# Slot and weight rows side by side in free PSUM banks, waits for their copies inside the first expert step, embedding scaled by GpSimd

### What does this kernel compute?

```python
def hier_moe(h, w_rg, b_rg, w_re, b_re, w1, w3, w2):
    ...   # each token gets two experts of its best group, with weights w
    combine = jnp.sum(jax.nn.one_hot(e_id, N_EXPERTS, dtype=jnp.float32) * w[..., None], axis=1).astype(h.dtype)
    out = jnp.zeros_like(t)
    for e in range(N_EXPERTS):
        act = jax.nn.silu(t @ w1[e]) * (t @ w3[e])
        out = out + (combine[:, e:e + 1] * act) @ w2[e]
    return out.reshape(bsz, L, D)

def decoder_layer(...):
    ...
    x = x + hier_moe(rmsnorm(x, lw['g_ffn']), ...)
    e = rmsnorm(p.astype(x.dtype) @ lw['w_ple_proj'], lw['g_ple'])
    x = x + jax.nn.sigmoid(rmsnorm(x, lw['g_ple_gate']) @ lw['w_ple_gate']) * e
```

### What was edited?

The slot rows go to banks 4 and 7, the weight rows to the banks of the first two gathers (`X0[1]` and `X0[0]`, banks 5 and 1), as soon as ScalarE has copied those gathers out. ScalarE copies the weight rows between the embedding's Ln and its Exp. TensorE enters the loop when the step list (`steps`) is there, and waits for the row copies in the first step, after the third of eight weight chunks, ahead of the first put-back. The embedding's scaling is split: GpSimd multiplies by the norm `rs2`, counted by a new semaphore `e_norm`, and VectorE multiplies by the gain in `gate_out` at the end, where a tensor_tensor becomes a scalar_tensor_tensor. VectorE matches the slots of the second half turn before it waits for the weight rows.

```diff
--- before.py
+++ after.py
@@ -413,10 +413,10 @@
         pe_mid = Steps(sem("pe_mid"), ["st", "pT", "route"] + [f"ht{i}" for i in range(4)] + ["cum", "ht4", "ht5"]
                        + [f"e{j}" for j in range(8)] + ["erms", "rows", "wrow"])
         act_mid = Steps(sem("act_mid"), ["sqf0", "sqf1", "st"] + [f"sqf{j}" for j in range(2, 6)] + ["pT", "sqf6", "sqf7", "rsq"]
-                        + [f"hi{i}" for i in range(4)] + ["exp", "hi4", "hi5"] + [f"e{j}" for j in range(8)] + ["ers", "wrow"])
+                        + [f"hi{i}" for i in range(4)] + ["exp", "hi4", "hi5"] + [f"e{j}" for j in range(8)] + ["erl", "wrow", "ers"])
         dve_mid = Steps(sem("dve_mid"), [n for j in range(8) for n in (f"x2_{j}", f"xf{j}", f"acc{j - 1}") if n != "acc-1"]
                         + ["acc7", "rsF", "M", "dsub", "pick0", "wAB", "steps", "rows"])
-        e_sum = sem("e_sum")
+        e_sum, e_norm = sem("e_sum"), sem("e_norm")
         tok_f32, tok_lo = sem("tok_f32"), sem("tok_lo")
         accf = back[0][:]
         acce = Gs[:, 0:T]
@@ -702,6 +702,9 @@
                     pool.wait_ge(e_sum, j)
                 ins = eng.tensor_copy(acce, sq[:, 0, :]) if j == 0 else eng.tensor_tensor(acce, acce, sq[:, j, :], ALU.add)
                 ins.then_inc(e_sum, 1)
+            pool.wait_ge(act_mid.sem, act_mid.at("ers"))
+            for k in range(KC):
+                eng.tensor_tensor(eT[:, k, :], eT[:, k, :], rs2, ALU.mult).then_inc(e_norm, 1)
 
 
         @block.scalar
@@ -945,11 +948,11 @@
             for i in range(BT):
                 x_out(i, i + 1, X0[i], xq[0])
             act.wait_ge(pe_mid.sem, pe_mid.at("erms"))
-            ch(act_f(rs2, bank[6][:, 0:T], ACT.Ln, bias=EPS, scale=1.0 / D))
+            ch.step(act_f(rs2, bank[6][:, 0:T], ACT.Ln, bias=EPS, scale=1.0 / D), act_mid, "erl")
+            act.wait_ge(pe_mid.sem, pe_mid.at("wrow"))
+            ch(act_f(WABrow[:, 0, :], X0[1][:, 0:T], ACT.Copy))
+            ch.step(act_f(WABrow[:, 1, :], X0[0][:, 0:T], ACT.Copy), act_mid, "wrow")
             ch.step(act_f(rs2, rs2, ACT.Exp, scale=-0.5), act_mid, "ers")
-            act.wait_ge(pe_mid.sem, pe_mid.at("wrow"))
-            ch(act_f(WABrow[:, 0, :], bank[7][:, 0:T], ACT.Copy))
-            ch.step(act_f(WABrow[:, 1, :], bank[6][:, 0:T], ACT.Copy), act_mid, "wrow")
             ch(act_f(sg_T[:, 0, 0:1], WABrow[:, 0, 0:1], ACT.Silu))
             act.wait_ge(dve_mid.sem, dve_mid.at("steps"))
             n_loops = act.value_load(steps[0:1, NE + XSTEPS:NE + XSTEPS + 1], min_val=2, max_val=3)
@@ -1366,17 +1369,13 @@
             ch.step(v.tensor_scalar(steps[:, NE + XSTEPS:NE + XSTEPS + 1], r_xe[0:1, NE - 1:NE], 1.0, float(NE // LS), ALU.min, ALU.add), dve_mid, "steps")
             ch(v.tensor_copy(rowid[:], cst[:, K_ROW:K_ROW + 1]))
             dve.wait_ge(pe_mid.sem, pe_mid.at("rows"))
-            ch(v.tensor_copy(ABrow[:, 0, :], bank[2][:, 0:T]))
-            ch.step(v.tensor_copy(ABrow[:, 1, :], bank[4][:, 0:T]), dve_mid, "rows")
+            ch(v.tensor_copy(ABrow[:, 0, :], bank[4][:, 0:T]))
+            ch.step(v.tensor_copy(ABrow[:, 1, :], bank[7][:, 0:T]), dve_mid, "rows")
             n_loops = dve.value_load(steps[0:1, NE + XSTEPS:NE + XSTEPS + 1], min_val=2, max_val=3)
             dve.sem_inc(cmb_done.sem, 4)
-            dve.wait_ge(act_mid.sem, act_mid.at("ers"))
-            for k in range(KC):
-                ch(v.scalar_tensor_tensor(out=eT[:, k, :], in0=eT[:, k, :], scalar=par[:, C_GPLE + k:C_GPLE + k + 1],
-                                          in1=rs2, op0=ALU.mult, op1=ALU.mult))
-            dve.wait_ge(act_mid.sem, act_mid.at("wrow"))
             dve.wait_ge(gathered.sem, BT)
             match_slots(lambda ins: ch.tell(ins, picked, 1))
+            dve.wait_ge(act_mid.sem, act_mid.at("wrow"))
             with dve.Fori(0, n_loops) as q:
                 ch.enter(q, 3 * LS + 6 * 2)
                 for j in range(LS):
@@ -1417,7 +1416,9 @@
 
             def gate_out(j):
                 dve.wait_ge(act_end.sem, act_end.at(f"sig{j}"))
-                ch(v.tensor_tensor(sgu, sg[j % 2], eT[:, j, :], ALU.mult))
+                dve.wait_ge(e_norm, j + 1)
+                ch(v.scalar_tensor_tensor(out=sgu, in0=sg[j % 2], scalar=par[:, C_GPLE + j:C_GPLE + j + 1], in1=eT[:, j, :],
+                                          op0=ALU.mult, op1=ALU.mult))
                 ch.step(v.tensor_tensor(xT[:, j, :], xT[:, j, :], sgu, ALU.add), dve_end, f"x4_{j}")
                 ch.step(v.tensor_scalar(xg[:, j, :], xT[:, j, :], par[:, C_GFIN + j:C_GFIN + j + 1], None, ALU.mult), dve_end, f"xg{j}")
 
@@ -1766,18 +1767,17 @@
             mm(bank[6][:, 0:T], ones, acce, start=True, stop=True).then_inc(pe_mid.sem, 1)
             for i in range(2):
                 for c, (t0, n) in enumerate(TK):
-                    ins = mm((bank[2], bank[4])[i][:, t0:t0 + n], ABs[0:n, i, c:c + 1].to_broadcast([n, P]), ident[0:n, 0:n], start=True, stop=True)
+                    ins = mm((bank[4], bank[7])[i][:, t0:t0 + n], ABs[0:n, i, c:c + 1].to_broadcast([n, P]), ident[0:n, 0:n], start=True, stop=True)
             ins.then_inc(pe_mid.sem, 1)
             pe.wait_ge(dve_mid.sem, dve_mid.at("wAB"))
-            pe.wait_ge(act_mid.sem, act_mid.at("ers"))
+            pe.wait_ge(x_ready.sem, 2)
             for i in range(2):
                 for c, (t0, n) in enumerate(TK):
-                    ins = mm((bank[7], bank[6])[i][:, t0:t0 + n], wAB[0:n, i, c:c + 1].to_broadcast([n, P]), ident[0:n, 0:n],
+                    ins = mm((X0[1], X0[0])[i][:, t0:t0 + n], wAB[0:n, i, c:c + 1].to_broadcast([n, P]), ident[0:n, 0:n],
                              start=True, stop=True)
             ins.then_inc(pe_mid.sem, 1)
-            pe.wait_ge(dve_mid.sem, dve_mid.at("rows"))
+            pe.wait_ge(dve_mid.sem, dve_mid.at("steps"))
             n_loops = pe.value_load(steps[0:1, NE + XSTEPS:NE + XSTEPS + 1], min_val=2, max_val=3)
-            pe.wait_ge(act_mid.sem, act_mid.at("wrow"))
             pe.sem_inc(w_free.sem, 8)
             with pe.Fori(0, n_loops) as q:
                 for j in range(LS):
@@ -1796,6 +1796,9 @@
                         if k % 4 == 3:
                             ins.then_inc(w_free.sem, 1)
                         if k in (2, 6):
+                            if k == 2 and j == 0:
+                                pe.wait_ge(dve_mid.sem, dve_mid.at("rows"))
+                                pe.wait_ge(act_mid.sem, act_mid.at("wrow"))
                             if k == 2:
                                 pe.wait_ge(y_ready.sem, y_ready.at(q, j))
                                 pe.wait_ge(back_ready.sem, back_ready.at(q, j))
```

### What did one profiled run look like?

How to read it: one execution, slowest core, us unless ns; L and a number is a source line. 1 busy time by engine, 2 the same in 40 slices (tenths; PEclk the granted TensorE clock), 3 DMA queues, 4 the chain that set the end, 5 groups by cost and what they waited for, 6 DMA issues and landing times.

```text
span 989.8 us, 16549 instructions
## 1 busy us (share of the span) xinstructions
PE 878.4 (89%) x5345; PEld 670.8 (68%) x5345; DVE 590.7 (60%) x1092; ACT 418.3 (42%) x720; POOL 172.3 (17%) x220
## 2 busy tenths in 40 slices
PE   6589899888989898899967999977999999999996
PEld 4478879878878887878857998765434444344474
DVE  2786777878787877878786552275324333243454
ACT  2457574565656547475656332164111111111142
POOL 0035233251422424134220000041000000000000
PEclk9879997999999899798978999977999999999998
DMA  7154461725527372461727531971999999999601
GB/s 205 43 122 128 116 188 46 211 75 142 144 64 201 85 196 79 114 177 52 215 68 218 167 106 42 301 288 43 359 396 391 396 391 396 393 396 393 223 1 48
DMA packets 208603, 188.54 MB, mean 190 GB/s; under 512 B 8000, under 2 KB 166392, under 8 KB 208568
## 3 DMA queue, kind: packets, MB, share of 16 engines
q1 hardware_dynamic: 206116, 186.53, 58.7%
q10 hardware_dynamic: 2452, 1.57, 0.6%
HBM read 176.88 MB, written 11.21 MB: 190 GB/s over the span
## 4 chain that ended last, share of the span: by engine, by line
PE 58%; DVE 17%; issue 12%; ACT 7%; POOL 2%; DVEq 1%; DMA 1%; POOLq 0%; SPq 0%; ACTq 0%
PE bank L1794 12%; PE bank L1822 6%; PE bank L1656 5%; PE bank L1756 4%; PE bank L1489 3%; PE bank L1842 3%; PE bank L1491 3%; PE bank L1490 3%; PE bank L1685 3%; PE bank L1562 2%; PE bank L1660 2%; DVE cv L1099 2%; DVE wlo L1032 2%; PE bank L1750 2%; DVE arena L1217 2%
## 5 line engine op out<-in xcount | busy, mean ns | idle before, releaser
L1489 PE MATMUL bank<-h_hi,whi 128*128 128x288 f32 x640 | 205.1, 320 | 25.1 <-DVE wlo L1032 25.0
L1490 PE MATMUL bank<-h_lo,whi 128*128 128x288 f32 x640 | 196.9, 308 | 0.0
L1491 PE MATMUL bank<-h_hi,wlo 128*128 128x288 f32 x640 | 196.4, 307 | 0.0
L1489 PEld LDWEIGHTS bank<-h_hi,whi 128*128 128x128 f32 x640 | 128.7, 201 | 36.6 <-DVE wlo L1032 31.4
L1386 DVE TENSOR_TENSOR xT<-xT,bank 128x288 f32<-128x288 f32 x128 | 49.5, 449 | 151.8 <-PE bank L1756 151.8
L1490 PEld LDWEIGHTS bank<-h_lo,whi 128*128 128x128 f32 x640 | 128.7, 201 | 0.9
L1491 PEld LDWEIGHTS bank<-h_hi,wlo 128*128 128x128 f32 x640 | 128.3, 200 | 0.0
L734 ACT ACTIVATE whi<-wb 128x1024 fp32r<-128x1024 f32 x82 | 86.9, 1060 | 89.2 <-PE bank L1491 76.6
L1032 DVE TENSOR_TENSOR wlo<-wb,whi 128x1024 fp32r<-128x1024 f32 x82 | 107.0, 1306 | 23.5 <-ACT whi L734 16.5
L959 ACT ACTIVATE Gs<-bank 128x512 f32<-128x512 f32 x16 | 9.6, 597 | 145.4 <-PE bank L1794 145.4
L1822 PE MATMUL bank<-wb,a_T 128*64 128x512 f32 x256 | 58.5, 598 | 4.7 <-DVE a_T L1395 4.7
(11 more groups left out here) (377 smaller groups left out, 1609.5 us busy)
## 6 DMA issues: line engine op xcount, KB each, us to landing
wb<-in_w SPq DMA_DIRECT2D x80, 1024.0 KB, 11.6
wb<-in_w_in SPq DMA_DIRECT2D x80, 512.0 KB, 3.9
wb3a<-in_w SPq DMA_DIRECT2D x16, 1024.0 KB, 11.5
arena<-in_state_ssd SPq DMA_DIRECT2D x16, 512.0 KB, 5.6
out_new_ssd_s<-arena SPq DMA_DIRECT2D x16, 512.0 KB, 6.1
wb<-in_w_br_ssd SPq DMA_DIRECT2D x16, 512.0 KB, 3.9
wb<-in_w_br_lru SPq DMA_DIRECT2D x8, 512.0 KB, 4.2
wb<-in_w_out SPq DMA_DIRECT2D x8, 512.0 KB, 4.3
```

What stands on the lines that cost most here:

```text
L1489: mm(bP[i % 2][:, 0:T], hi, h_hi[:, k, :], start=(k == 0), stop=False)
L1490: mm(bP[i % 2][:, 0:T], hi, h_lo[:, k, :], start=False, stop=False)
L1491: ins = mm(bP[i % 2][:, 0:T], lo, h_hi[:, k, :], start=False, stop=(k == KC - 1))
```

### How fast was the old version?

| | |
|---|---|
| median of three runs | 986.37 us (986.36 to 993.99) |
| the profiled execution's own time | 991.62 us |
| span of its profile | 989.8 us |
| PE busy | 878.4 us (89%) |
| DVE busy | 590.7 us (60%) |
| ACT busy | 418.3 us (42%) |
| POOL busy | 172.3 us (17%) |
| HBM traffic | 190 GB/s over the span |

### What was predicted before the run?

The prediction took TensorE to set the pace where the change acts. Its terms, 4.0 + 2.9 - 0.1 = 6.8 us off 986.37 us, gave 979.6 us, with a range of 977.0 to 985.0.

### Faster or slower?

The edit saved 0.75% of the run time.

| | before | after |
|---|---|---|
| median of 20 runs | 988.05 us (982.83 to 993.99) | 980.32 us (976.04 to 984.31) |
| the profiled execution's own time | 991.62 us | 980.96 us |
| span of its profile | 989.8 us | 979.1 us |
| PE busy | 878.4 us | 873.5 us |
| DVE busy | 590.7 us | 588.7 us |

The ratio of the times is 0.9925 with a 95% interval of 0.991 to 0.9939: the kernel became faster by 7.4 us (6.0 to 8.9), which is 988.05 us times one minus the ratio. The 986.37 us of before was the median of the first three runs; twenty give 988.05.

A forecast was written before the change was run, and what follows sets the result against it.

The forecast's parts named there:

- Whatever moves the start of the expert loop moves the end by as much: Expert loop: steps follow with no wait over 0.3 us, so an earlier start carries through unless a later wait takes it back.
- The pause for the norm goes, and with it the low clock: Before the loop: TensorE's 2.46 us idle goes and the clock stays at 1.00, if the remaining pause stays near 1.3 us.
- the clock in the first step: Loop's first step: twelve opening matmuls (5.39 us against 2.75 in the last step) and first put-back, about 2.9 us won.
- The copies of the weight rows leave the path: Loop entry: ScalarE's two copies (0.9 us) have time until the third weight chunk, so TensorE needn't idle for them.
- the 4 us with the pause for the register load and the entry taken off: Loop entry: first expert matmul near 681.0 instead of 685.04 us, 4 us earlier, with TensorE's register load and loop entry exposed.
- The scaling on GpSimd is free: Embedding's scaling on GpSimd: starts near 682.5 us, needs about 6.4 us, 250 us before its use.
- The longer multiply at the end costs 0.1 us: Kernel's end: gain factor folded into VectorE's multiply costs some 0.05 us more, only the last of eight exposed; 0.1 subtracted.
- The strongest rival: Loop entry and mixer: new pause or GpSimd's sharing with VectorE lowers clock, delays first adds; 987.5 us, no separate chance given.

### Why was the prediction right?

The prediction was 979.6 us, with a range of 977.0 to 985.0, from 986.37 us; measured were 980.32 us, from 988.05 us as the better known start. That the two times lie 0.7 us apart is in part luck: the start was taken 1.7 us too low and the gain 0.6 us too small, and these errors work against each other. The main cause of the measured gain is that TensorE enters the expert loop without its two pauses, 2.46 us for the embedding's norm and 1.53 us for the copies of the weight rows, and so also keeps its full clock. From the start of the slot-row matmuls to ScalarE's first copy of an expert product, the stretch, the kernel took 20.92 us before and 12.53 us after.

- **Whatever moves the start of the expert loop moves the end by as much.** Right. In the loop TensorE's waits are 0.5 us at the longest after the change and 0.3 us longer in sum than before, and the 8.39 us won at the entry are within the interval of what the whole kernel gained, 6.0 to 8.9 us.
- **The pause for the norm goes, and with it the low clock.** Right, and the larger part. With this one wait put back (and ScalarE's Exp moved ahead of its copies again) the stretch took 18.15 us: 2.46 us of pause, and 3.2 us more because the granted clock was 0.50 for the weight rows and the opening of the first step. With the kernel before left as it was, and only extra matmuls put into its two pauses, the clock stayed at 1.00 and the stretch took 16.88 us: 4.04 of the 8.39 us are the clock. The prediction had 1.36 us for the faster weight rows (in its 4.0) and 2.9 us for the clock in the first step, 4.3 together.
- **The copies of the weight rows leave the path.** Right, but the gain at the loop's entry was mis-sized. The prediction left a pause of about 1.3 us for TensorE's register load and the loop's entry and put the first expert matmul 4 us earlier. Measured from the start of the slot rows, it starts after 2.75 us and not after 8.30: 5.55 us earlier. The pause isn't there at all. This term, the 4 us with the pause for the register load and the entry taken off, is the step that failed. It was 1.5 us too small: 1.3 us are the pause, and the rest is that the row matmuls ended a little earlier than counted. The forecast leaned on a pause of 1.29 us in which VectorE had loaded the same register, and that was no measure of the load: VectorE also waited for ScalarE's norm in it, and went on 0.03 us after the norm was there. With the waits put back in front of the loop a pause of 1.53 us returned, of which the last copy leaves 0.59 us for the entry; without a wait in front of it the entry cost nothing that the trace shows. Where TensorE's load and entry go then isn't shown. VectorE does show 1.02 us of issue time after its copies.
- **The scaling on GpSimd is free.** Right for the path: 6.26 us of work, begun 5.60 us after the start of the slot rows, where 6.4 and 5.8 were forecast, and TensorE had no wait from it. The prediction didn't say that the move was needed. With the scaling back on VectorE the stretch took 18.19 us, by a stall of 3.65 us in the first step and the low clock after it. In the kernel before, VectorE's slack while TensorE waited had hidden those 4.4 us of scaling.
- **The longer multiply at the end costs 0.1 us.** The multiply did grow, from 0.46 to 0.52 us, but the end as a whole became shorter: from the first copy of an expert product to the end the changed kernel took 291.75 us against 292.14. TensorE's pause before the last norm was 2.32 us and not 2.66, for a reason that is open.
- **The strongest rival** was 987.5 us: a lower clock from the new pause or from GpSimd's work beside VectorE, and delayed first adds. It didn't come as a time, but half of its mechanism did: sharing with GpSimd stretched VectorE's slot matching from 2.87 to 3.80 us, and its first adds began 1.3 us late. They still ended 1.1 us before TensorE needed their banks, and the clock stayed at 1.00. Its fear of the clock was the right one to have, though: what lowered the clock at the loop's entry in these runs were pauses of TensorE of 2.46 us and more, and the change leaves none there.

The sum had 6.8 us, 6.9 of them for the stretch. The stretch won 8.4 us, the whole kernel 7.4 us (6.0 to 8.9). Of the 1.5 us between forecast and stretch 1.3 are the pause that was budgeted and didn't occur.

### What carries over to other kernels?

Price a pause of TensorE by its own length and by the clock after it: here a wait of 2.46 us put into the changed kernel cost 5.6 us, and a wait of 1.53 us cost 1.6 us. Where a wait can't go, cheap matmuls into a free bank can hold the clock: they alone gave 4 us here. And when TensorE starts earlier, look at once for the work of another engine that the old wait had hidden (4.4 us on VectorE here), since it can become the next wait; here it did, and brought the low clock back with it.

### What did the runs show of the hardware?

- **The clock after pauses.** After 2.46 us (in two kernels) and 3.65 us without a matmul TensorE came back at 0.50. After 1.09, 1.53 and 0.69 us, with the clock full when they began, it came back at 1.00. The fall doesn't come a fixed time into the pause: worked out from the windows, the clock fell 2.4 to 2.5 us after the last matmul in the kernel before, about 1.8 us after it with the norm awaited in the changed kernel, and about 2.8 us after it in the stall that the scaling on VectorE brought. Each is one trace. So which way a pause between 1.5 and 2.5 us comes out isn't shown: at the end of the changed kernel TensorE came back at 1.00 after 2.32 us (from 970.86 to 971.40 us).
- **How long the low clock stays.** In the kernel before, the clock was back at 1.00 about 10 us after TensorE had resumed, 1.53 us of them a second pause. In the changed kernel with the norm awaited, which has no second pause, it was back about 6 us after, and as long after the stall of 3.65 us. Whether the second pause is the reason wasn't tried by itself.
- **VectorE beside GpSimd.** While GpSimd multiplied two tensors in SBUF, VectorE's three tensor_scalar took 2.06 us (1.12 alone) and its three scalar_tensor_tensor 2.76 us (1.51 alone), in the kernel that awaits the norm; GpSimd's eight products went from 6.26 to 6.69 us. The four adds that read one operand from PSUM took 1.55 us in either case. The Trainium skill, "SBUF — State Buffer", Who interferes with whom, says that VectorE and GpSimd share one pair of SBUF ports as an exclusive lock, that tensor_scalar and instructions with two SBUF inputs can contend for it, and that one with at most one SBUF input outside the two-port modes doesn't. The trace agrees on which of the three kinds get slower. In the changed kernel the slot matching, begun at 678.38 us, took 3.80 us and not 2.87 as in the kernel before. VectorE's first adds began at 682.40 us, 1.3 us later than the 0.80 us after a put-back's start at which they begin elsewhere (680.29 + 0.80 = 681.09); 0.9 of them are the slower matching, and TensorE had no wait from it.
- **The end of the kernel.** Before the last norm TensorE pauses for 2.66 us in the kernel before and 2.32 us in the changed one, and its next three matmuls take 0.90 and 0.55 us. The pause was 2.66 us with the kernel before and its pauses filled, and 2.27 us with the scaling on VectorE, though both have the old multiply; so the multiply isn't the reason, and what shortened it was not tried.
